# Reordering the end of a convolution block and its channel statistics

### What is the reference?

```python
def conv_tail(u_padded, g, w_dw, b_dw, ln_g, ln_b, w_out):
    c = lax.conv_general_dilated(u_padded, w_dw[:, None, :], window_strides=(1,), padding='VALID',
                                 dimension_numbers=('NWC', 'WIO', 'NWC'), feature_group_count=CONV_CH)
    c = layer_norm(c + b_dw, ln_g, ln_b)
    return (jax.nn.silu(c) * jax.nn.silu(g)) @ w_out

h = x @ w_in                      # 2048 -> 3 * 2048
a, b, g = jnp.split(h, 3, axis=-1)
u = a * jax.nn.sigmoid(b)         # conv_tail runs on u, width 31; the last 30 rows of u are an output
x = layer_norm(ALPHA * x + conv_tail(u_padded, g, ...), post_ln_g, post_ln_b)
```

### Which lines change?

In channel tile 15 the projections a, b and g all come before blocks 54 to 59, and the transposes of the new convolution state (u) move from after the sums to between the last blocks, into banks of their own. cst has eight buffers instead of four. The sums go straight into the banks pR, where the reciprocal deviation (by Ln and Exp in place of Sqrt and RECIPROCAL) and the scaled mean are formed in place, first for phase 0 alone; the two tiles of phase 0 are scaled and put through the swish before the other phases' statistics. The 16 sample columns get small tiles of their own. TensorE's first output tile goes row by row of the weights over all four banks instead of bank by bank. The last weight load waits until all of Cn is there; lnGe, lnBe and x32e load at other points. The wait of vector_tail for lnGe and lnBe is split in two.

```diff
     if ct < 2:
         return [(p, r) for r in range(3) for p in "abg"]
     c = [("c", 4 * (ct - 2) + b) for b in range(4)]
     if ct == 15:
         d = [("c", 56 + b) for b in range(4)]
-        return [("a", 0), ("b", 0), c[0], ("a", 1), ("b", 1), c[1], ("a", 2), c[2], ("b", 2), c[3],
-                ("g", 0), d[0], ("g", 1), d[1], ("g", 2), d[2], d[3]]
+        return [("a", 0), ("b", 0), c[0], ("a", 1), ("b", 1), c[1], ("a", 2), ("b", 2), ("g", 0), ("g", 1), ("g", 2),
+                c[2], c[3], d[0], ("u", 0), d[1], ("u", 1), d[2], ("u", 2), d[3], ("u", 3)]
     return [("a", 0), ("b", 0), c[0], ("g", 0), ("a", 1), c[1], ("b", 1), ("g", 1), c[2], ("a", 2), ("b", 2), c[3],
             ("g", 2)]
...
@@ -298,7 +302,7 @@
         Ust.append(t)
     wpoly, p = sb("wpolys", [128, 64, 36], BF, p)
     cst = []
-    for i in range(4):
+    for i in range(8):
         t, p = sb("cst%d" % i, [128, NC], BF, p)
         cst.append(t)
...
@@ -374,12 +370,10 @@
         pg = [ps(es, "pg%d" % i, [128, 512], F32) for i in range(2)]
         pc = [ps(es, "pc%d" % i, [128, 512], F32) for i in range(2)]
     with ExitStack() as es:
-        pst = [None] * 4
-        for s in (2, 3, 0, 1):
-            pst[s] = [ps(es, "pst%d_%d" % (s, i), [128, 512], F32) for i in range(2)]
+        pU = ps(es, "pU", [64, 2048], F32)
     with ExitStack() as es:
-        ps(es, "pst23", [128, 2048], F32)
-        pU = ps(es, "pU", [64, 2048], F32)
+        pSm = ps(es, "pSm", [128, 4, 2, 16], F32)
     with ExitStack() as es:
         pE = [ps(es, "pE%d" % i, [128, 512], F32) for i in range(4)]
...
@@ -506,9 +502,10 @@
                 sp.wait_ge(c_act, 4 * ct + b + 1)
                 if ct >= 2 and b == 0:
                     sp.wait_ge(c_ld[ct % 2], 64 * (ct // 2))
-                sp.dma_start(out=cs[ct % 2][b], in_=cst[b][:]).then_inc(c_st[b], 16)
+                k = (4 * ct + b) % 8
+                sp.dma_start(out=cs[ct % 2][b], in_=cst[k][:]).then_inc(c_st[k], 16)
             for b in range(4):
-                sp.wait_ge(c_st[b], 16 * (ct + 1))
+                sp.wait_ge(c_st[(4 * ct + b) % 8], 16 * (ct // 2 + 1))
                 sp.dma_start(out=Cn[32 * b:32 * b + 32, ct, :, :],
                              in_=cs[ct % 2][b].rearrange("(s c) t -> c s t", s=4)).then_inc(c_ld[ct % 2], 16)
...
@@ -529,9 +526,6 @@
                 results_back(ct - 1)
         results_back(15)
-        sp.wait_ge(g_pe, 48)
-        sp.dma_start(out=lnGe[:], in_=plgd[1]).then_inc(lne_ld, 16)
         def load_xe(n):
             if TILES_E[n] is None:
...
@@ -555,11 +549,11 @@
                 sp.dma_start(out=y_p[r0:r0 + 509:4, :], in_=x32e[n % 3][:]).then_inc(y_st[n % 3], 16)
         sp.wait_ge(conv_pe, 64)
         load_xe(0)
+        sp.dma_start(out=lnGe[:], in_=plgd[1]).then_inc(lne_ld, 16)
         sp.wait_ge(sum_pe, 4)
         load_xe(1)
-        sp.dma_start(out=lnBe[:], in_=plbd[1]).then_inc(lne_ld, 16)
-        sp.wait_ge(ut_act, 1)
+        sp.wait_ge(ut_act, 4)
         for s in range(4):
             t0 = 1 if s < 2 else 0
             r0 = 4 * t0 + s - 2
@@ -567,8 +561,9 @@
             for b in range(2):
                 sp.dma_start(out=nc_s[b, 14 + s:30:4, :], in_=ut_sb[16 * s + 8 + 4 * b:16 * s + 12 + 4 * b, :]
                              ).then_inc(ut_st, 16)
+        load_xe(2)
         sp.wait_ge(ut_st, 192)
-        load_xe(2)
+        sp.dma_start(out=lnBe[:], in_=plbd[1]).then_inc(lnb_ld, 16)
         for n in range(9):
             store_y(n)
...
@@ -749,6 +744,13 @@
                     if r == 0:
                         pe.wait_ge(stT_dve, 1)
                     depthwise(r)
+                elif part == "u":
+                    if r == 0:
+                        pe.wait_ge(u_dve, 48)
+                    for c in range(4 * r, 4 * r + 4):
+                        ins = pe.transpose(out=pU[:, c * 128:(c + 1) * 128], in_=utail[:, c, :], identity=ident32[:])
+                    ins.then_inc(ut_pe, 1)
                 else:
                     project(ct, part, r)
         for b in range(4):
@@ -756,33 +758,43 @@
         pe.wait_ge(s2_dve, 65)
         pe.wait_ge(sg_act, 48)
+        pe.wait_ge(ut_act, 4)
         for s in range(4):
-            pe.matmul(pst[s][0][:, 0:NC], lhsT=pmask[:, s, :], rhs=S1[:], start=True, stop=True)
-            pe.matmul(pst[s][1][:, 0:NC], lhsT=pmask[:, s, :], rhs=S2[:], start=True, stop=True).then_inc(sum_pe, 1)
-        pe.wait_ge(mr_dve, 2)
-        for ct in range(16):
-            ins = pe.transpose(out=pU[:, ct * 128:(ct + 1) * 128], in_=utail[:, ct, :], identity=ident32[:])
-        ins.then_inc(ut_pe, 1)
-        pe.wait_ge(mr_dve, 4)
+            pe.matmul(pR[s][:, 0:256], lhsT=pmask[:, s, :], rhs=S2[:, 0:256], start=True, stop=True)
+            pe.matmul(pR[s][:, 256:512], lhsT=pmask[:, s, :], rhs=S1[:, 0:256], start=True, stop=True)
+            pe.matmul(pSm[:, s, 0, :], lhsT=pmask[:, s, :], rhs=S2[:, 264:280], start=True, stop=True)
+            pe.matmul(pSm[:, s, 1, :], lhsT=pmask[:, s, :], rhs=S1[:, 264:280], start=True, stop=True).then_inc(sum_pe, 1)
+        pe.wait_ge(sms_dve, 1)
         for n, tile in enumerate(TILES_E):
             m = 32 if tile is None else 128
+            def h_tile(kk):
+                if tile is None:
+                    return hs[:, kk, :]
+                s, half = tile
+                return G4[:, kk, s, 8 + 128 * half:136 + 128 * half]
+            if n == 0:
+                for kk in range(16):
+                    if kk in (0, 5, 8, 11, 14):
+                        pe.wait_ge(co_ld[(0, 5, 8, 11, 14).index(kk)], 16)
+                    if kk % 4 == 0:
+                        pe.wait_ge(h_pool, kk // 4 + 1)
+                    for cg in range(4):
+                        ins = pe.matmul(pE[cg][:], lhsT=h_tile(kk), rhs=Wk[kk][:, cg * 512:(cg + 1) * 512],
+                                        start=(kk == 0), stop=(kk == 15))
+                        if kk == 15:
+                            ins.then_inc(ye_pe, 1)
+                continue
             for cg in range(4):
-                if n >= 1:
-                    pe.wait_ge(ze_dve, 4 * (n - 1) + cg + 1)
+                pe.wait_ge(ze_dve, 4 * (n - 1) + cg + 1)
                 for kk in range(16):
-                    if n == 0 and cg == 0 and kk in (0, 5, 8, 11, 14):
-                        pe.wait_ge(co_ld[(0, 5, 8, 11, 14).index(kk)], 16)
                     if cg == 0 and kk % 4 == 0:
                         pe.wait_ge(h_pool, 4 * n + (kk // 4 + 1 if tile is not None else 4))
-                    if tile is None:
-                        h = hs[:, kk, :]
-                    else:
-                        s, half = tile
-                        h = G4[:, kk, s, 8 + 128 * half:136 + 128 * half]
-                    ins = pe.matmul(pE[cg][0:m, :], lhsT=h, rhs=Wk[kk][:, cg * 512:(cg + 1) * 512],
+                    ins = pe.matmul(pE[cg][0:m, :], lhsT=h_tile(kk), rhs=Wk[kk][:, cg * 512:(cg + 1) * 512],
                                     start=(kk == 0), stop=(kk == 15))
                 ins.then_inc(ye_pe, 1)
...
@@ -885,9 +897,9 @@
         def depthwise_out(k):
             act.wait_ge(conv_pe, k + 1)
-            if k >= 4:
-                act.wait_ge(c_st[k % 4], 16 * (k // 4))
-            act.activation(out=cst[k % 4][:], in_=pc[k % 2][:, 0:NC], func=AF.Identity, bias=bpoly[:, k:k + 1], scale=1.0)
+            if k >= 8:
+                act.wait_ge(c_st[k % 8], 16 * (k // 8))
+            act.activation(out=cst[k % 8][:], in_=pc[k % 2][:, 0:NC], func=AF.Identity, bias=bpoly[:, k:k + 1], scale=1.0)
             if k >= 2:
                 act.wait_ge(s2_dve, k)
             act.activation(out=sq[k % 2][:], in_=pc[k % 2][:, 0:NC], func=AF.Square, bias=bpoly[:, k:k + 1],
@@ -905,13 +917,25 @@
                         x1_evac(8)
                 elif part == "c":
                     depthwise_out(r)
+                elif part == "u":
+                    act.wait_ge(ut_pe, r + 1)
+                    act.activation(out=ut_sb[:, 512 * r:512 * r + 512], in_=pU[:, 512 * r:512 * r + 512], func=AF.Copy,
+                                   scale=0.5).then_inc(ut_act, 1)
         for b in range(4):
             depthwise_out(60 + b)
         def squared_mean(s):
             act.wait_ge(sum_pe, s + 1)
-            act.activation(out=m2[s][:], in_=pst[s][0][:, 0:NC], func=AF.Square, scale=1.0 / 2048).then_inc(m2_act, 1)
+            act.activation(out=m2[s][:], in_=pR[s][:, 256:512], func=AF.Square, scale=1.0 / 2048).then_inc(m2_act, 1)
+        def reciprocal_deviation(s):
+            act.wait_ge(var_dve, s + 1)
+            act.activation(out=m2[s][:], in_=m2[s][:], func=AF.Ln, bias=epst[:], scale=1.0).then_inc(lnv_act, 1)
+            act.wait_ge(lnv_act, s + 1)
+            act.activation(out=pR[s][:, 0:256], in_=m2[s][:], func=AF.Exp, scale=-0.5)
+            act.activation(out=m2[s][:], in_=m2[s][:], func=AF.Exp, scale=-0.5).then_inc(r_act, 1)
```

(119 more changed lines are left out.)

### What did one profiled run look like?

How to read it: one execution, slowest core, us unless ns; L and a number is a source line. 1 busy time by engine, 2 the same in 40 slices (tenths; PEclk the granted TensorE clock), 3 DMA queues, 4 the chain that set the end, 5 groups by cost and what they waited for, 6 DMA issues and landing times.

```text
span 1273.7 us, 20873 instructions; the slowest of 8 cores (1265.5 to 1273.7 us)
## 1 busy us (share of the span) xinstructions
PE 1139.8 (89%) x7152; PEld 625.8 (49%) x7152; DVE 601.4 (47%) x1118; ACT 444.3 (35%) x919; POOL 348.1 (27%) x333
## 2 busy tenths in 40 slices
PE   1979989989899877699999999999999999459996
PEld 1534444444444433344456666666666666324442
DVE  0320137647557655387761222322223226369996
ACT  1211135345345455223232122222222222256674
POOL 1210012112122222200000344433344338024564
PEclk9999989989999988699999999999999999769998
DMA  8695792344225130884338699775677756961234
GB/s 124 113 153 79 109 126 29 47 65 58 39 39 67 20 49 1 169 223 162 133 83 135 94 135 138 117 123 90 96 104 114 117 90 113 148 195 76 109 108 165
DMA packets 104147, 132.41 MB, mean 104 GB/s; under 512 B 6414, under 2 KB 93070, under 8 KB 98990
## 3 DMA queue, kind: packets, MB, share of 16 engines
q0 software_dynamic: 66288, 69.54, 41.1%
q1 hardware_dynamic: 37756, 61.54, 16.4%
HBM read 172.03 MB, written 29.70 MB: 158 GB/s over the span
## 4 chain that ended last, share of the span: by engine, by line
PE 76%; DVE 8%; issue 6%; DMA 6%; ACT 3%; POOL 0%; DVEq 0%; SPq 0%; ACTq 0%; POOLq 0%
PE psA L597 25%; PE pC L700 10%; PE pg L717 9%; PE pa L717 9%; PE pb L717 9%; PE pc L729 5%; DMA cs<-cst 2%; PE pE L785 2%; DMA xb<-xcat 2%; DVE zt L1177 2%; PE pS L614 2%; DVE x32e L970 1%; PE pOD L632 1%; DMA ck<-ck 1%; PE psT L646 1%
## 5 line engine op out<-in xcount | busy, mean ns | idle before, releaser
L597 PE MATMUL psA<-W,B 128*128 128x512 bf16 x896 | 217.9, 402 | 4.6 <-DVE SG L1056 2.4
L597 PEld LDWEIGHTS psA<-W,B 128*128 128x128 bf16 x896 | 89.0, 103 | 119.7 <-issue 33.9
L1276 POOL TENSOR_TENSOR E<-cmask,wpolys 128x1152 bf16<-128x1152 bf16 x64 | 133.7, 2120 | 0.4
L597 PE MATMUL psA<-B,W 128*128 128x512 bf16 (+1 forms) x768 | 131.0, 326 | 2.4 <-DVE SG L1056 2.4
L717 PE MATMUL pa<-x1T,cw 128*128 128x368 bf16 (+1 forms) x768 | 125.8, 316 | 0.3 <-issue 0.3
L717 PE MATMUL pb<-x1T,cw 128*128 128x368 bf16 (+1 forms) x768 | 125.8, 316 | 0.0
L717 PE MATMUL pg<-x1T,cw 128*128 128x368 bf16 (+1 forms) x768 | 125.8, 316 | 0.0
L785 PE MATMUL pE<-Wk,G 128*128 128x512 bf16 x512 | 113.1, 383 | 3.7 <-DVE x32e L970 2.3
L1245 POOL TENSOR_TENSOR B<-og,SG 128x256 bf16<-128x256 f32 (+1 forms) x76 | 48.1, 632 | 200.4 <-DVE og L1082 166.1
L700 PE MATMUL pC<-W,B 128*128 128x512 bf16 x432 | 97.7, 384 | 2.5 <-POOL B L1245 2.5
L717 PEld LDWEIGHTS pb<-x1T,cw 128*128 128x128 bf16 x768 | 74.7, 97 | 42.2
(11 more groups left out here) (137 smaller groups left out, 1436.0 us busy)
## 6 DMA issues: line engine op xcount, KB each, us to landing
cw<-cwin POOLq DMA_DIRECT2D x16, 1536.0 KB, 18.6
W<-wina POOLq DMA_DIRECT2D x10, 2048.0 KB, 19.9
x32c<-xcat SPq DMA_DIRECT2D x9, 1024.0 KB, 6.7
x1s<-x32c SPq DMA_DIRECT2D x9, 1024.0 KB, 4.7
x32e<-x1s SPq DMA_DIRECT2D x8, 1024.0 KB, 6.0
y_p<-x32e SPq DMA_DIRECT2D x8, 1024.0 KB, 3.9
W<-waout POOLq DMA_DIRECT2D x3, 2048.0 KB, 18.5
xb<-xcat POOLq DMA_DIRECT2D x10, 512.0 KB, 6.8
```

Of the source, the lines that this page charges most:

```text
L597: ins = pe.matmul(psA[c % 2][:, 0:cols], lhsT=lhsT(kk), rhs=rhs(kk), start=(kk == 0), stop=(kk == 15))
L1276: pool.tensor_tensor(out=E4[k % NE][:], in0=cmask[:].unsqueeze(1).broadcast_to([128, 36, 32]), in1=wpoly[:, k, :].unsqueeze(2).broadcast_t ...
```

### How fast was the old version?

| what | value |
|---|---|
| time before, median of 3 runs | 1275.16 us (1272.95 to 1276.63) |
| the profiled execution | 1274.75 us, span of the slowest core 1273.7 us |
| busy over the span | PE 89%, DVE 47%, ACT 35%, POOL 27% |
| PE busy, 1092 to 1102 us | 0.00 of 10.00 us |
| PE busy, 1102 to 1112 us | 6.80 of 10.00 us, granted clock 0.67 |
| PE busy, 1112 to 1131.7 us | 3.59 of 19.70 us, granted clock 0.50 |
| PE and DVE busy, 1200 to 1235 us | 34.40 and 32.49 of 35.00 us |
| one projection group of 16 matmuls; one depthwise block of 9 | 2.55 to 2.66 us; 1.24 us |
| RECIPROCAL of the deviation, 128x280; one scaling step of zt | 1.89 us; 0.69 us |

### Did it help?

Run time stayed within half a per cent, down by 0.24%.

The changed kernel takes 1272.47 us (median of 20 runs), the kernel before 1276.16 us beside it (20 runs). In some executions of either kernel the cores of one die run at a lower granted clock and the time is longer; the ratio, 0.9976 with a 95% interval of 0.9967 to 0.9984, leaves these out, and by it the change is 3.1 us faster (2 to 4), where 6 were forecast. The forecast range held the time; the gain is half of what the sum gave. In the profiled executions the slowest core's span went from 1273.7 to 1270.3 us.

The account below looks back on a forecast made before the run. TensorE bounds the kernel up to the tail; then waits through stores and VectorE set the first drain. Sums at 1104 plus 36 us gave 1140 us, 6 us earlier, and the end moves equally: 1269 us, range 1260 to 1278.

Parts of the forecast that it names:

- forecast gain of 6 us: First drain of tile 0 at 1140 us, 6 us earlier than 1146.33; the end moves by as much.
- the late Up load: Channel tile 15: SyncE stores late blocks 54 and 55 first, Up moves from 1080.6 to about 1087.5 us, taking 10 us.
- The change takes away the 7.06 us wait for a buffer, but makes the last Up load late.: Channel tile 15: eight buffers remove the 7.06 us wait; blocks 54 and 55 finish about 7 us later, delaying Up.
- The weight loads start just ahead of the Up load.: After blocks 54 and 55: weight loads start near 1085.5 us, Up at about 1087.5 us.
- Up takes 10 us, so that the last four blocks run from about 1098 us.: End of channel tile 15: Up load among weight loads taken as 10 us, last four blocks from about 1098 us.
- The sums are whole near 1104 us.: After the last four blocks, begun about 1098 us: sums whole near 1104 us, not at 1102.
- The first drain comes 36 us after the sums, so at 1140 us.: Tail, sums to tile 0's first drain: about 36 us in place of 44.4, so 1104 + 36 = 1140 us.
- The 36 us themselves: Sums to first drain: 7.5 us scaled mean, two tiles at 5.6, 3 swish, 8.5 other statistics, 5.6 third tile.
- The last weights and tile 0's matmuls fit beneath.: Tail: weights and tile 0's matmuls fit beneath the about 36 us from the sums to the first drain.

### Why the forecast gain of 6 us came out as 3

The gain is small because the new order of channel tile 15 gives back 6.9 of about 10 us (both uncertain by about 2). With the old order put back and all else as changed, the kernel is 10 us faster than before (ratio 0.9922). The new order makes blocks 54 and 55 late; SyncE stores them before it issues the last Up load; so Up is issued at 1085.32 us, 1.6 us after the output-weight loads, and lands after 11.8 us in place of 3.1. The stores of channel tile 14 follow it and take 15.0 to 23.4 us, and those of channel tile 15, the last that Cn needs, are issued only behind them, at 1112.47 us. With Up moved ahead of those stores in SyncE's queue, and the order left new, 5.2 us came back. With the two weight loads held back, Up landed in 3.74 us and the stores of channel tile 14 in 3.4 to 4.0.

The forecast had priced the late Up load, and it still gave 6 us. It had followed the delay along one way, from Up through the sums to the first drain of output tile 0, and not along the other, from the stores through Cn to the same drain. That second way was the one that ended last.

Point by point:

- *The change takes away the 7.06 us wait for a buffer, but makes the last Up load late.* Right. The wait is gone and a wait of 10.94 us for Up stands in its place. With four buffers put back in the changed kernel, the sums came 6.5 us later and the kernel lost 6.1 us, so the new order could not do without eight.
- *The weight loads start just ahead of the Up load.* Right, by 1.6 us. I had both 2 us too late (1085.5 and 1087.5 against 1083.73 and 1085.32): blocks 54 and 55 were done at 1078.04 us, not 1080.5.
- *Up takes 10 us, so that the last four blocks run from about 1098 us.* It took 11.8 us by the DMA rows, and with the earlier issue the blocks began at 1097.46 us: two errors that cancelled.
- *The sums are whole near 1104 us.* They were whole at 1106.36 us, the end of VectorE's last addition; this term was 2.4 us too small. From the start of the last four blocks to the sums I had left 6 us, and it took 8.9. Four blocks of 1.24 us are 5 us, but after each block come ScalarE's copy and square and VectorE's two additions, and the last of these end 2.1 us after the last matmul. TensorE was slow besides: the first two blocks took 3.74 us, where two took 2.32 us before the idle time. The granted clock was 1.00 over those earlier two (1075.7 to 1078.0 us), 0.62 while TensorE waited (1088.0 to 1097.4 us) and 0.61 over the first two blocks after it (1097.5 to 1101.2 us); these are means, with 1.00 for 2.4 GHz and 0.50 for 1.2 GHz.
- *The first drain comes 36 us after the sums, so at 1140 us.* This is the step that failed. It lets the sums alone set the first drain and has no term for the wait for Cn. Cn was whole at 1120.51 us, and the first drain came 22.10 us after that, at 1142.61. The distance is the same 22.1 us in the three other kernels whose last quarter of tile 0 waited for Cn: with the old order (1115.93 and 1138.04), with Up moved ahead (1116.35 and 1138.45) and with the third weight load issued early (1126.48 and 1148.58). So with sums at 1104 us as forecast, and Cn as it was, the first drain would still have come near 1142.6 us, 3.7 earlier than before and not 6. The profile before had shown this way: its chain ran through a store of 16.51 us, and the last quarter of tile 0 waited 6.35 us for Cn.
- *The 36 us themselves* were a good figure for the way through the sums, and the 36.25 measured (1106.36 to 1142.61) agree with them by luck, since the two ways ended within about 2 us of each other. With four buffers, where the last quarter found Cn whole, it took 35.6 us; on the two cores of the changed kernel that waited only 0.3 us for Cn it took 34.4 and 35.4. By these the sums alone would have put the first drain at 1140.7 to 1142.0 us (an estimate). A first drain at 1140 us needed both the sums near 1105 us and Cn near 1118.
- *The last weights and tile 0's matmuls fit beneath.* Just so: TensorE waited 1.59 us for the third load and ended tile 0 at 1141.0 us, with the first drain at 1142.61. With that tile bank by bank, VectorE waited nearly 2 us for each of three banks. And with the third load issued early, the stores were caught longer, Cn was whole 6 us later and 4.6 us were lost: holding it back for Cn is what the 3.1 us gain rests on, and the forecast had not counted it as a part that brings anything.

The 3.7 us of the two profiles are themselves not all the change. Their slowest cores differ before it acts: TensorE starts the last projection a, up to which both kernels do the same work, at 1064.89 us before and at 1063.57 after. So 1.3 of the 3.7 us are not the change's.

The Trainium skill, page "DMA: Bandwidth & Descriptors", section "Queues, rings and completion order", says that each DMA engine takes turns between the queues that have work for it, a packet at a time. The traces agree in kind: the 288 KB of Up took 3.1 us with no weight load in flight and 11.8 beside them. The turns themselves are seen in no run here.

What stays open: how the 2.2 us gained between Cn and the first drain divide between the logarithm in place of the reciprocal and the earlier second tile. No run took those apart. Nor is it known why three cores of the changed kernel waited only 7.3 to 7.6 us for Up and ended near 1260 us, where the other five waited 9.3 to 10.9 us and ended near 1269; they had reached the end of the projections 4 to 7 us earlier.

### What carries over to other kernels?

When the order of one engine's work is changed, follow the results through the queue that issues their transfers: what stands behind them there moves too. Then look at what is in flight at the new time of issue, since a transfer that takes 3 us alone took 12 here among large loads. Check each way to the same consumer separately, because relieving one shows only until the other ends last; the forecast here summed one way and missed the one that ended last. And count the time from the last matmul to the last addition, not the matmuls alone.

### What was not expected of the hardware?

Small transfers suffered far more than their size suggests. The four 70 KB stores of channel tile 14 took 3.4 to 4.0 us with the weight loads held back, and 15.0 to 23.4 us beside two weight loads of 1536 KB and the 288 KB load of Up. The large loads varied too: the same 1024 KB of weights took 31.6 us when issued with the other two weight loads (the kernel before), 18.1 us when issued after them, near x32e and lnGe (the changed kernel), and 38.58 us with all of them issued close together.
